# Four weight sums of every gate and up block made by VectorE from single loads, in place of an adding DMA

### What is the reference?

```python
def swiglu(h, wg, wu, wd):
    return (jax.nn.silu(h @ wg) * (h @ wu)) @ wd
...
for l in range(DEPTH):
    hp = hp + 0.5 * swiglu(rmsnorm(hp, norm_ffn1[l]), w_ffn1_gate[l], w_ffn1_up[l], w_ffn1_down[l])
    ...
    hp = hp + merge(og, ar, gla_norm[l], oa, attn_norm[l], w_out[l])
    ...
    hp = hp + 0.5 * swiglu(rmsnorm(hp, norm_ffn2[l]), w_ffn2_gate[l], w_ffn2_up[l], w_ffn2_down[l])
```

### What does the change do?

Nothing is added by DMA any more. SP loads w10 alone (256 KB) into the second half of `raw_y`, and w11 into `raw_q` as before. `v_sums` on DVE makes four sums in place of two: w10 + w00 into the first half of `raw_y`, w10 + w11 into the second half, and then the two of v. `y_summed` is one semaphore that DVE counts. POOL loses its 88 DMAs, and its `skews` stand together, four at the start (layer 0) and four at the start of layer 1. In the OUT loop `y_split` moves from n = 2 to n = 5, behind `v_sums`; at the start of the kernel `v_sums(0)` moves ahead of `y_split(0)`, and the first w11 load is issued three x loads earlier than it was.

```diff
+        y_part, y_summed = sem("y_part"), sem("y_summed")
...
-                    sp.dma_start(raw_y[0][:, :, :], gate_up1[0, 0, 0, :, :, 0:SUB].rearrange("t p c -> p t c"))\
-                        .then_inc(y_loaded[0], 16)
+                    sp.dma_start(raw_y[0][:, 1, :], gate_up1[0, 0, 0, 1][:, 0:SUB]).then_inc(y_loaded[0], 16)
+                    sp.dma_start(raw_q[0][:, :], gate_up1[0, 0, 0, 1][:, SUB:2 * SUB]).then_inc(q_loaded[0], 16)
...
-                    sp.dma_start(raw_y[b % 2][:, :, :], w[:, :, 0:SUB].rearrange("t p c -> p t c"))\
-                        .then_inc(y_loaded[b % 2], 16)
+                    sp.dma_start(raw_y[b % 2][:, 1, :], w[1][:, 0:SUB]).then_inc(y_loaded[b % 2], 16)
...
-                pool.wait_ge(y_loaded[b % 2], 16 * (b // 2 + 1))
-                pool.dma_start(raw_y[b % 2][:, :, :], gate_up[layer, i, mat, 1].rearrange("p (t c) -> p t c", t=2),
-                               accum_op=ALU.add).then_inc(y_summed[b % 2], 16)
...
-                ffn_sums(2 * layer, gate_up1)
+                skews(layer * B_HEADS)
+                skews(layer * B_HEADS + 4)
...
-                act.wait_ge(y_summed[b % 2], 16 * (b // 2 + 1))
+                act.wait_ge(y_summed, b + 1)
...
-                    elif n == 2:
-                        y_split(b)
                     elif n == 3:
                         q_split(b)
+                    elif n == 5:
+                        y_split(b)
...
-                dve.wait_ge(y_summed[b % 2], 16 * (b // 2 + 1))
+                dve.wait_ge(y_loaded[b % 2], 16 * (b // 2 + 1))
+                dve.wait_ge(q_loaded[b % 2], 16 * (b // 2 + 1))
+                dve.tensor_tensor(raw_y[b % 2][:, 0, :], raw_y[b % 2][:, 1, :], raw[n % 2][:, 0:SUB], ALU.add).then_inc(y_part, 1)
+                dve.wait_ge(y_part, b + 1)
+                dve.tensor_tensor(raw_y[b % 2][:, 1, :], raw_y[b % 2][:, 1, :], raw_q[b % 2][:, :], ALU.add).then_inc(y_summed, 1)
+                dve.wait_ge(y_summed, b + 1)
...
+            v_sums(0)
             y_split(0)
-            v_sums(0)
```

More of the change, by code:

```diff
@@ L339, in encoder_step @@
         y_loaded = [sem(f"y_loaded{s}") for s in range(2)]
-        y_summed = [sem(f"y_summed{s}") for s in range(2)]
+        y_part, y_summed = sem("y_part"), sem("y_summed")
         q_loaded = [sem(f"q_loaded{s}") for s in range(2)]
@@ L496, in side_loads @@
                 if b:
-                    sp.dma_start(raw_y[b % 2][:, :, :], w[:, :, 0:SUB].rearrange("t p c -> p t c"))\
-                        .then_inc(y_loaded[b % 2], 16)
+                    sp.dma_start(raw_y[b % 2][:, 1, :], w[1][:, 0:SUB]).then_inc(y_loaded[b % 2], 16)
                 if b >= 2:
                     sp.wait_ge(q_lo, b - 1)
-                sp.dma_start(raw_q[b % 2][:, :], w[1][:, SUB:2 * SUB]).then_inc(q_loaded[b % 2], 16)
+                if b:
+                    sp.dma_start(raw_q[b % 2][:, :], w[1][:, SUB:2 * SUB]).then_inc(q_loaded[b % 2], 16)
             def ffn_loads(f, gate_up, down):
@@ L576, in squares @@
                     pool.tensor_tensor(sq_acc[:, :], sq_acc[:, :], sq_tmp[:, :], ALU.add).then_inc(sq_step, 1)
-            def sums(b, gate_up):
-                layer, i, mat = b // (2 * BLOCKS), b % BLOCKS // 2, b % 2
-                pool.wait_ge(y_loaded[b % 2], 16 * (b // 2 + 1))
-                pool.dma_start(raw_y[b % 2][:, :, :], gate_up[layer, i, mat, 1].rearrange("p (t c) -> p t c", t=2),
-                               accum_op=ALU.add).then_inc(y_summed[b % 2], 16)
[L585 to L592, removed]
             pool.wait_ge(ext_made, 2)
@@ L655, in _ @@
                     inverse_rms(("B", j), slice(A_HEADS + 2 * j, A_HEADS + 2 * j + 2), HD)
-                for n in range(2):
-                    sums(first_block(2 * layer + 1, 0) + n, gate_up2)
                 squares(3 * layer + 2, PAIRED)
-                ffn_sums(2 * layer + 1, gate_up2)
                 if layer < DEPTH - 1:
-                    for n in range(2):
-                        sums(first_block(2 * layer + 2, 0) + n, gate_up1)
                     squares(3 * layer + 3, PAIRED)
@@ L1848, in _ @@
                         split_lo(U + (OUT + 2 + n), n % 2, KT * P)
-                    if n == 2:
-                        y_split(b)
-                    elif n == 3:
+                    if n == 3:
                         q_split(b)
```

### What did one profiled run look like?

One profiled execution on the slowest core, in us unless ns is written; L12 is line 12 of the kernel. 1 busy time (PEld: TensorE's weight loads), 2 busy tenths in 40 slices (PEclk: granted clock), 3 DMA queues, 4 the chain that ended last, 5 costly groups with the idle time before them and its releaser, 6 DMA issues.

```text
span 2135.5 us, 38907 instructions
## 1 busy us (share of the span) xinstructions
PE 2075.6 (97%) x16332; PEld 2015.7 (94%) x16332; DVE 1413.8 (66%) x1983; ACT 959.9 (45%) x1494; POOL 275.5 (13%) x250
## 2 busy tenths in 40 slices
PE   5999999999999999999999999999999999999996
PEld 5999999998889899999989999999888889999996
DVE  6768577544547867658886775864545488675774
ACT  5535254232553635435463543532335446353551
POOL 1100001300113100000310000031020130000004
PEclk9999999999999999999999999999999999999998
DMA  6655463221313456646344654522231236454542
GB/s 181 160 148 159 136 167 103 92 71 59 116 62 119 132 155 163 174 119 163 114 130 138 162 152 116 154 80 88 74 126 59 79 108 161 123 157 139 149 108 72
DMA packets 99453, 265.10 MB, mean 124 GB/s; under 512 B 16336, under 2 KB 16384, under 8 KB 99280
## 3 DMA queue, kind: packets, MB, share of 16 engines
q1 hardware_dynamic: 75152, 200.65, 28.6%
q0 software_dynamic: 24128, 61.97, 14.8%
HBM read 255.28 MB, written 11.44 MB: 125 GB/s over the span
## 4 chain that ended last, share of the span: by engine, by line
PE 89%; DVE 7%; ACT 2%; DMA 1%; issue 0%; SPq 0%; DVEq 0%; ACTq 0%
PE pu L690 25%; PE px L768 22%; PE pu L768 22%; PE px L690 12%; PE px L940 2%; DVE wl L1395 1%; PE px L907 1%; PE px L918 1%; DVE zl L1468 1%; PE px L883 1%; PE px L889 1%; DMA raw<-in_w_out 1%; PE pu L717 1%; DVE zf L1449 0%; DVE zxl L1463 0%
## 5 line engine op out<-in xcount | busy, mean ns | idle before, releaser
L1037 ACT ACTIVATE wh<-raw 128x1024 fp32r<-128x1024 f32 (+1 forms) x116 | 118.0, 1017 | 343.2 <-PE pu L690 224.0
L690 PE MATMUL pu<-zh,wh 128*128 128x272 f32 x1056 | 231.4, 300 | 4.7 <-DVE wl L1395 3.7
L582 POOL DMA_DIRECT2D raw_y<-in_gate_up x88 | 77.0, 875 | 1195.5 <-DMA raw_y<-in_gate_up 1195.5
L690 PE MATMUL pu<-zh,wl 128*128 128x272 f32 x1056 | 218.5, 288 | 0.0
L690 PE MATMUL pu<-zl,wh 128*128 128x272 f32 x1056 | 217.9, 288 | 0.0
L1395 DVE TENSOR_TENSOR wl<-raw,wh 128x1024 fp32r<-128x1024 f32 (+2 forms) x140 | 171.7, 1227 | 48.9 <-ACT wh L1037 39.0
L690 PEld LDWEIGHTS pu<-zh,wh 128*128 128x128 f32 x1056 | 164.1, 188 | 25.8 <-issue 16.6
L690 PEld LDWEIGHTS pu<-zl,wh 128*128 128x128 f32 x1056 | 165.9, 188 | 0.0
L690 PEld LDWEIGHTS pu<-zh,wl 128*128 128x128 f32 x1056 | 165.1, 189 | 0.0
L1412 DVE TENSOR_TENSOR wl<-raw,wh 128x1024 fp32r<-128x1024 f32 x88 | 109.4, 1244 | 57.7 <-ACT wh L1060 57.4
L1060 ACT ACTIVATE wh<-raw 128x1024 fp32r<-128x1024 f32 x88 | 93.2, 1059 | 111.8 <-PE pu L768 39.1
(11 more groups left out here) (279 smaller groups left out, 6541.7 us busy)
## 6 DMA issues: line engine op xcount, KB each, us to landing
raw<-in_gate_up SPq DMA_DIRECT2D x88, 512.0 KB, 4.4
raw_y<-in_gate_up SPq DMA_DIRECT2D x88, 512.0 KB, 3.9
raw_y<-in_gate_up POOLq DMA_DIRECT2D x88, 512.0 KB, 5.7
raw<-in_down SPq DMA_DIRECT2D x64, 512.0 KB, 3.8
raw<-in_w_in SPq DMA_DIRECT2D x50, 512.0 KB, 3.4
raw_q<-in_gate_up SPq DMA_DIRECT2D x88, 256.0 KB, 3.7
raw<-in_down SPq DMA_DIRECT2D x32, 384.0 KB, 3.9
raw<-in_w_out SPq DMA_DIRECT2D x16, 512.0 KB, 3.5
```

What stands on the lines that cost most here:

```text
L582: pool.dma_start(raw_y[b % 2][:, :, :], gate_up[layer, i, mat, 1].rearrange("p (t c) -> p t c", t=2), accum_op=ALU.add).then_inc(y_summed[ ...
L690: mm = pe.matmul(out[:, a, 0:HALF], w[slot][:, k * P:(k + 1) * P], z[:, k, a * HALF:(a + 1) * HALF], start=(first and n == 0), stop=(last ...
L1037: act.activation(unit_hi[slot][0:rows, 0:columns], raw_of(("unit", U))[0:rows, 0:columns], ACT.Copy)\
```

### How fast was the old version?

| what | value |
|---|---|
| median of 3 runs | 2137.47 us (2137.01 to 2144.78) |
| profiled execution, its own time | 2137.27 us |
| its span | 2135.5 us |
| TensorE matmul busy | 2075.6 us (97%) |
| VectorE busy | 1413.8 us (66%) |
| ScalarE busy | 959.9 us (45%) |
| GpSimd busy | 275.5 us (13%) |
| moved by DMA | 265.10 MB, mean 124 GB/s |

### Faster or slower?

New time over old: 1.0057, so slower.

The changed kernel took 2151.9 us, the median of 7 runs (2149.37 to 2153.97), beside 2140.37 us for the kernel before (7 runs, 2137.01 to 2144.78). The ratio is 1.0057, with a 95% interval of 1.0046 to 1.0068: 11.5 us slower. The forecast was 2149.6 us, 12.1 over the median of the three runs of the kernel before that stood then, 2137.47 us; with seven runs that median is 2140.37. Forecast and measured slowdown thus differ by 0.6 us, and the 2.3 us between 2149.6 and 2151.9 come from the base, which is 2.9 higher.

What follows compares the result with a forecast made beforehand. TensorE, busy 2075.6 of 2135.5 us, bounds the kernel; added DVE work costs only where tiles come just in time. 5.1 + 2.5 + 3.2 + 1.4 = 12.2 us gave 2149.6 us, 0.57% slower; 8-in-10 range 2143 to 2157.

Steps and rivals of the forecast that it cites:

- eight places that pay: Start +2.5 us; third blocks, f = 0 +0.8, f = 1, 2, 3 +1.44 each; two mixer edges +1.6 each; f = 1 to f = 2 +1.4.
- The third block of f = 0: Third block of the first feed-forward: the y tile comes just in time, so 1.44 us of delay become 0.8 of stall.
- The mixer edge: From mixer to f = 1 and f = 3: sums +1.44, stretched y split +1.1, earlier `w_out` -1.0, net 1.6 us each.
- Inside the groups: Blocks within a group: no cost, blocks stay at 10.59 us, DVE keeps 0.51 us idle per block.
- Rival 1: Mixer edges give back more through POOL's earlier squares and `w_out`: 7.4 us slower, 2144.9 us; chance 0.27.
- Rival 2: TensorE's clock falls at the three new stalls of 1.6 us: +9 us, 2159 us; chance 0.08.
- Rival 3: DVE becomes the bound inside the groups, 80 blocks costing 16 us: 2166 us; chance 0.05.
- Rival 4: Faster, from hidden waits on the adding DMA or vanishing 1.2 GHz stretches: about 2125 us; chance 0.03.
- removal of the adding DMA: Inside the feed-forwards: POOL and the adding DMA are in none of the chain's waits, so the sum has 0.
- the bias copies: The four `skews` now at the start, beside the loads: taken as 0, with 4 us as upper bound.
- A rule weighed: DVE and GpSimd share a port lock, so removing 88 DMAs could free DVE; a row showed no hold, taken as 0.

Runs made afterwards that it cites:

- experiment 2: Changed kernel with the two y sums of each feed-forward's third block made in its first block: 2146.38 us, 1.0029 of the kernel before.
- experiment 3: Changed kernel with ACT's y split moved behind a token split and its squares at the start: 2152.03 us, one run.
- experiment 4: Changed kernel with all four sums moved from n = 4 to n = 5 of the OUT loop: 2148.97 us, 1.0042 of the kernel before.
- experiment 6: Changed kernel with the edits of experiment 2, experiment 3 and experiment 4 together: 2141.63 us, 1.0008 of the kernel before.
- experiment 7: Changed kernel with the second v sum made twice in every block: 2169.51 us, 1.014 of the kernel before.
- experiment 1: Kernel before, adding DMA kept, with the two v sums made twice in every block: 2154.88 us, 1.0068 of the kernel before.
- experiment 5: Kernel before with only v_sums moved from n = 4 to n = 5 of the OUT loop: 2134.39 us, 0.9973 of the kernel before.

### Why was the prediction right?

**The places and their sizes.** Seven of the eight places that pay cost what was forecast within 0.13 us, and experiments 2, 3 and 4 each work on one kind of them and get back 5.5, 1.5 to 2.2, and 2 x 1.6. Experiment 6 does all three and is back within 0.8 us of the kernel before.

**The third block of f = 0** was mis-sized: 1.12 in place of 0.8. The prediction took all of the 0.65 us between the end of the y split and the product's start as slack; only 1.44 - 1.12 = 0.32 was. The missing 0.33 could be read from the kernel before: in f = 1 the y split ended at 730.23, 0.11 us ahead of 730.34, and the block was still 0.20 too long. TensorE's timeline there shows the first two matmuls of the product:

```profile
730.28 0.39 PE L768 MATMUL px<-zxh,yh 128*128 128x272 f32 x1
730.51 0.28 PE L768 MATMUL px<-zxl,yh 128*128 128x272 f32 x1
```

The matmul ahead of them starts at 730.05, and in the stream they are 0.126 us apart, so the product was due at 730.18, 0.16 before the time that the prediction took from the chain. It starts 0.05 behind the end of the split, and its first matmul takes 0.23 and not 0.126, which is another 0.10. These three are 0.31.

**The mixer edge** came out as it was composed. From the start of OUT to the raw load the changed kernel is 1.10 us faster (the load starts 3.19 later where OUT starts 4.29 later; 1.0 was forecast), because the earlier `w_out` meets TensorE's units. From the raw load to the first block it is 24.03 us and not 21.46: 2.57, forecast 1.44 + 1.1.

**Inside the groups** nothing was paid, with 0.70 us of DVE idle per block (0.51 forecast). How close that was, experiment 7 shows: 0.72 more and the groups stretch.

**Rival 1** (the edges give back more) fell as argued. Counted from the start of OUT, POOL's first square is 5.7 us earlier (3.49 where it was 9.21), but the second has to wait for the unit that DVE adds at n = 1 and is only 1.3 earlier. It still runs beside DVE's split and the staging operation behind it, which took 1.88 us as before. **Rival 2** (the clock falls at the new stalls): at the first three-product stretch of f = 1 the 45 matmuls took 7.21 us, less than the 7.86 before, and the blocks behind the third-block stalls, for which TensorE sat idle for 1.4 us at most, are at 10.59. A little longer it did happen: in experiment 7 TensorE waits 2.12 us in the third block of f = 1, the granted clock behind it is 0.50, and the 60 matmuls take 9.31 us in place of 7.83; behind the same 2.12 us in f = 3 it doesn't fall. So this rival was nearer than its chance of 0.08 says. The clock differences of this profile lie elsewhere. **Rival 3**: not here, but in experiment 7. **Rival 4** (faster) has nothing in the trace.

**What the prediction missed.** It priced the removal of the adding DMA at nothing inside the feed-forwards. In truth two things cancel there: the later sums alone would make the first `down` load late (experiment 1, 0.6 to 1.2 us in each feed-forward, 3.5 in all), and the removal makes it land in 3 to 4 rather than up to 9 us. That the sum came out right without either is luck. That this wait was near was to be read before: a load of 7.9 us stands in the earlier trace rows. The prediction used that row for the bias copies, where it cost nothing.

**A rule weighed, again.** The adding DMA's issue on POOL took no time from DVE: the sums are 0.69 us in the changed kernel, and 0.68 and 0.69 in the earlier trace rows. Beside POOL's squares DVE is stretched: the same y split took 2.30 us on the chain of the changed kernel and 1.13 in experiment 4. That goes with the narrower rule of the Trainium skill ("SBUF — State Buffer", section "Who interferes with whom"), by which a DVE instruction with two SBUF inputs contends with a GpSimd instruction that reads SBUF. The sums have two such inputs; the squares read SBUF. The prediction had left this condition out when it weighed the lock, and rightly went by its row, which shows no hold beside the DMA's issue.

### What carries over to other kernels?

When work moves to an engine that is 66% busy, the cost is not in the mean but at the few places where its tiles are made just in time; add up those places from the chain, and look at each whether the order there can put the new work ahead of the need. Transfers that are taken away give nothing while they are hidden, but look which loads were slow beside them and how near to the path they stood. And idle time is not all slack: DVE had 0.70 us idle per block, of which by experiment 7 some 0.4 could be used, and 0.72 us of work stretched the whole group. Measure the slack by adding work until the blocks grow, not by the busy time.

### What did the runs show of the hardware?

**The clock in a busy stretch.** In layer 0's mixer TensorE's granted clock fell in the changed kernel without any idle time of TensorE ahead of it. The same 18 matmuls on the chain, first in the changed kernel, then in the kernel before:

```profile
530.62 3.98 PE pu L671 x18
```

```profile
527.80 2.46 PE pu L690 x18
```

And the window (columns as in the earlier trace rows) that holds their beginning, again the changed kernel first:

```profile
525.00:533.00 8.00, 8.00 (x54) 5.94 (x53) 0.61 (x2) 0.92 (x3) 1.45 (x2) 0.87 0.05 17
```

```profile
525.00:533.00 8.00, 8.00 (x61) 6.33 (x60) 3.02 (x13) 2.89 (x5) 2.71 (x4) 1.00 0.14 39
```

TensorE is busy throughout in all of them (in the changed kernel from 470.40 on, by the windows), and yet part of the stretch ran at the lower level (1.2 GHz): from 531 to 534 the granted clock was 0.50. What stands ahead of it in both kernels are many small matmuls (32 x 32 weights, 128 columns). That cost 1.5 us in layer 0, and the mixer of layer 1 is 3.0 us longer in this profile (182.78 to 185.76). In all ten profiles the time from the mixer's first long piece on the chain (407.04 in the kernel before) to OUT is near 243.3, 244.9 or 246.3 us: steps of 1.5. The kernel before and experiment 5 have the shortest in both layers. Why it comes in some executions was not tried.

**Loads beside an adding DMA.** In f = 2 and f = 3, where no bias copies run beside them, a 384 KB load took up to 8.9 and 9.3 us in experiment 1; in the changed kernel, in the first `down` stretch of each feed-forward, it was 4.3 at most. It took 8.6 to 9.3 us in the five places where two adding DMAs of 512 KB were issued 2.7 to 3.4 us apart around it, and 5.1 to 6.3 in the four of the kernel before where they were 4.8 to 5.2 apart.
